# Loads of the first stage in another order, six value buffers for dilation 16, memory's values on chip, and a join in two levels

## What was changed

It has four parts. In the first stage the first half of panel 1 is loaded ahead of tile 3 of x; GpSimd scales tile 1; ACT and DVE split panel 1 before they square and average the rows; panel 2 is loaded and split earlier. In dilation 16 the values have six buffers in place of three, and the biases of the second tile of dilation 1 are loaded into four of them when they are free. Memory's values stay in a buffer on chip in place of a store and a load through DRAM. For dilation 1 the sums of PV are read from PSUM by the join itself, the second tile's from two banks of the recurrence; the second tile's join first joins the two other dilations, then that with dilation 1.

```diff
-        normed_out = sb("normed_out", [P, 2, BANK])
-        plain_out = keep["plain_out"]
+        plain_out, normed_out = (keep["v_mem"][:, n].rearrange("p (s c) -> p s c", s=2) for n in range(2))
...
         split_at = {}
-        for c in range(1, len(panels)):
+        for c in range(2, len(panels)):
             for half in range(2):
-                split_at.setdefault(first_slot[c - 1] + half, []).append((c, half))
+                split_at.setdefault((1 if c == 2 else first_slot[c - 1]) + half, []).append((c, half))
...
             load_x(1)
+            load_half(1, 0)
             load_x_t(3)
-            load_panel(1)
+            load_half(1, 1)
...
+                if i == 0:
+                    load_panel(2)
...
-                if i in first_slot and first_slot.index(i) + 2 < len(panels):
+                if i and i in first_slot and first_slot.index(i) + 2 < len(panels):
                     load_panel(first_slot.index(i) + 2)
...
             pool.memset(ones, 1.0).then_inc(ones_set, 1)
+            pool.wait_ge(gains_landed, 32)
+            pool.wait_ge(x_t_landed[1], 16)
+            pool.tensor_tensor(x_t[:, 1], x_t[:, 1], gains[:, 0].unsqueeze(2).broadcast_to([P, KT, P]), ALU.mult
+                               ).then_inc(gained, 1)
...
             high_part(3)
+            for half in range(2):
+                high_weights(1, half)
...
-            for n in range(1, RING):
+            low_x(1)
+            for n in range(2, RING):
                 gain_and_low(n)
+            for half in range(2):
+                low_weights(1, half)
...
-                if i == REPLICATE - 1:
+                if i == 1:
...
+V_RING = 6
...
-        bias1_last = bias4[:].rearrange("p h c -> p (h c)")[:, 0:4 * P].rearrange("p (e k) -> p e k", k=2 * P)
+        bias1_late = [v16[:, n].rearrange("p (e k) -> p e k", k=2 * P) for n in (4, 5, 0, 1)]
...
-        v16 = sb("v16", [P, 3, AW])
+        v16 = sb("v16", [P, V_RING, AW])
...
-        mem_out = keep["plain_out"]
+        v_mem = keep["v_mem"]
...
+        def mem_out(e):
+
+            c, m = divmod(e, 2)
+            return v_mem[:, m, 0:BANK] if c == 2 else v_mem[:, m, BANK:]
...
-        SHARE = [place[32 + 7] + 6, place[32 + 15] + 1]
-        JOIN = [place[32 + 7] + 9, place[32 + 15] + 6]
+        LAST = place[UNITS - 1]
+        SHARE = [LAST - 5, LAST - 2, LAST + 1]
...
-                if r >= 3:
-                    sp.wait_ge(pv_done, 16 + r - 2)
-                sp.dma_start(v16[:, r % 3], v_by_16[:, r]).then_inc(v16_landed[r % 3], 16)
+                if r >= V_RING:
+                    sp.wait_ge(pv_done, 16 + r - V_RING + 1)
+                sp.dma_start(v16[:, r % V_RING], v_by_16[:, r]).then_inc(v16_landed[r % V_RING], 16)
...
-                    if place[16 + r - 3] + 5 == s:
+                    if s == (place[4 + 2 * (r - 3)] if r < V_RING else place[16 + r - V_RING] + 5):
...
-                    if s == (place[20 + 2 * j] if j < 4 else place[6 + 2 * (j - 4)] if j < 7 else place[28]):
+                    if s == (place[22 + j] + 1 if j < 4 else place[31] + (1, 2, 4, 6)[j - 4]):
...
             for q in range(4):
-                if q == 3:
-                    sp.wait_ge(score_read, reads(place[UNITS - 1]))
                 sp.dma_start(quarter(raw, q), quarter(io["w_out"][0], q)).then_inc(ahead["panel"][q], 16)
             for t in range(OWN_TILES):
                 sp.wait_ge(others_landed[t], 32)
 
             for s in range(2):
-                sp.wait_ge(mem_stored[s], 16 * 2 * MEM_TILES)
+                sp.wait_ge(mem_stored[s], 16 * MEM_TILES)
...
-                    for t in range(OWN_TILES):
-                        if SHARE[t] <= s < SHARE[t] + 3:
-                            share(t, s - SHARE[t])
-                    if s in JOIN:
-                        join(JOIN.index(s))
+                    if s == LAST - 5:
+                        first_gaps()
+                    if s == LAST - 4:
+                        first_shares()
+                    if s == LAST - 3:
+                        scale_first()
+                    if s == LAST - 2:
+                        pair_gaps()
+                        add_first()
+                    if s == LAST - 1:
+                        sum_pair()
+                    if s == LAST:
+                        scale_first_own()
+                    if s == LAST + 1:
+                        last_gaps()
+                        add_pair()
+                    if s == LAST + 2:
+                        last_shares()
+                        scale_pair()
+                        join_first()
+                    if s == LAST + 3:
+                        join_last(0)
+                    if s == LAST + 5:
+                        join_last(1)
                     memory(s)
...
-            def join(t):
-                dve.wait_ge(sums_read, 5 + t)
-                dve.tensor_tensor(scaled[2].rearrange("p (h e) -> p h e", e=HD), o1[:, t, :, 0:HD],
-                                  gap[:, t, 2].unsqueeze(2).broadcast_to([P, HEADS, HD]), ALU.mult).then_inc(own_scaled, 1)
-                dve.wait_ge(own_scaled, 3 * t + 3)
-                dve.tensor_tensor(y[:, t, 0:AW], scaled[1], scaled[2], ALU.add).then_inc(joined, 1)
-                dve.wait_ge(joined, t + 1)
...
+            def scale_first_own():
+                dve.wait_ge(pv_done, 32 + HEADS)
+                dve.tensor_tensor(scaled[2].rearrange("p (h e) -> p h e", e=HD), o_acc.rearrange("p (h e) -> p h e", e=HD),
+                                  gap[:, 0, 2].unsqueeze(2).broadcast_to([P, HEADS, HD]), ALU.mult).then_inc(own_scaled, 1)
+
+            def join_first():
+                dve.wait_ge(own_scaled, 3)
+                dve.tensor_tensor(y[:, 0, 0:AW], scaled[1], scaled[2], ALU.add).then_inc(joined, 1)
+
...
+            def pair_gaps():
+
+
+                dve.wait_ge(others_landed[1], 32)
+                minus_max = [others[1][:, i, :, HD] for i in range(2)]
+                dve.tensor_tensor(least[:, 1], minus_max[0], minus_max[1], ALU.min).then_inc(join_chain, 1)
+                dve.wait_ge(join_chain, 6)
+                for i in range(2):
+                    x = dve.tensor_tensor(gap[:, 1, i], least[:, 1], minus_max[i], ALU.subtract)
+                x.then_inc(gap_ready, 1)
+
+            def sum_pair():
+                dve.wait_ge(gap_exped, 2)
+                for i in range(2):
+                    x = dve.tensor_tensor(shares[:, 1, i], gap[:, 1, i], others[1][:, i, :, HD + 1], ALU.mult)
+                x.then_inc(join_chain, 1)
+                dve.wait_ge(join_chain, 7)
+                dve.tensor_tensor(norm[:, 1], shares[:, 1, 0], shares[:, 1, 1], ALU.add).then_inc(join_chain, 1)
+
+            def add_pair():
+                dve.wait_ge(pair_scaled, 2)
+                dve.wait_ge(own_scaled, 2)
+                dve.tensor_tensor(scaled[0].rearrange("p (h e) -> p h e", e=HD), others[1][:, 0, :, 0:HD],
+                                  others[1][:, 1, :, 0:HD], ALU.add).then_inc(own_scaled, 1)
+
+            def last_gaps():
+
+
+                dve.wait_ge(weighed, UNITS)
+                dve.tensor_tensor(least_all[:], least[:, 1], o1[:, 1, :, 0], ALU.min).then_inc(join_chain, 1)
+                dve.wait_ge(join_chain, 9)
+                dve.tensor_tensor(late_gap[:, 0], least_all[:], least[:, 1], ALU.subtract)
+                dve.tensor_tensor(late_gap[:, 1], least_all[:], o1[:, 1, :, 0], ALU.subtract).then_inc(gap_ready, 1)
+
+            def last_shares():
+                dve.wait_ge(gap_exped, 3)
+                dve.wait_ge(join_chain, 8)
+                dve.tensor_tensor(shares[:, 1, 0], late_gap[:, 0], norm[:, 1], ALU.mult)
+                dve.tensor_tensor(shares[:, 1, 1], late_gap[:, 1], o1[:, 1, :, 1], ALU.mult).then_inc(join_chain, 1)
+                dve.wait_ge(join_chain, 10)
+                dve.tensor_tensor(inverse[:, 0], shares[:, 1, 0], shares[:, 1, 1], ALU.add).then_inc(join_chain, 1)
+                dve.wait_ge(join_chain, 11)
+                dve.reciprocal(inverse[:, 0], inverse[:, 0]).then_inc(join_chain, 1)
+                dve.wait_ge(join_chain, 12)
+                dve.tensor_tensor(late_gap[:], late_gap[:], inverse[:].broadcast_to([P, 2, HEADS]), ALU.mult
+                                  ).then_inc(shares_ready, 1)
+
+            def scale_pair():
+                dve.wait_ge(shares_ready, 2)
+                dve.wait_ge(own_scaled, 4)
+                pair = scaled[0].rearrange("p (h e) -> p h e", e=HD)
+                dve.tensor_tensor(pair, pair, late_gap[:, 0].unsqueeze(2).broadcast_to([P, HEADS, HD]), ALU.mult
+                                  ).then_inc(own_scaled, 1)
+
+            def join_last(half):
+
+                heads, cols = slice(half * 4, half * 4 + 4), slice(half * 4 * HD, (half + 1) * 4 * HD)
+                dve.wait_ge(pv_done, UNITS - 4 + 4 * half)
+                dve.wait_ge(joined, 1)
```

(83 more changed lines are left out.)

86 lines of the change are left out of this document (53 added, 33 removed).

## The program it belongs to

```python
h = rms_norm(x, norm1_g[l])
z = h @ w_in[l]
qa, ka, va, qh, fh, ih, gh = jnp.split(z, cuts, axis=-1)
...
for window, dilation in DILATED_PATTERNS:      # (128, 1), (512, 4), (2048, 16)
    o_b, lse_b = dilated_branch(qa, ka, va, window, dilation, slopes)
...
wts = jax.nn.softmax(jnp.stack(lses, axis=0), axis=0)
ya = jnp.sum(wts[..., None] * jnp.stack(outs, axis=0), axis=0).reshape(B_, S_, ATT_W)
oh = hgrn2_recurrence(qh, fh, ih, lower_bounds)
yh = rms_norm(oh, hg_onorm_g) * jax.nn.silu(gh)
x = x + jnp.concatenate([ya, yh], axis=-1) @ w_out[l]
...
km, vm = jnp.split(rms_norm(mem, mem_norm_g[l]) @ w_mkv[l], 2, axis=-1)
om = softmax(qm @ km.T / 16) @ vm              # 4 heads of 256 over 256 memory rows
x = x + om @ w_mo[l]
x = x + jnp.square(jax.nn.relu(rms_norm(x, norm3_g[l]) @ w_ff1[l])) @ w_ff2[l]
```

## The kernel as it stood

| what | value |
| --- | --- |
| median of 3 runs | 870.27 us (869.25 to 881.95) |
| the profiled execution | 871.78 us |
| its span, slowest core (core 4) | 870.0 us |
| spans of the 8 cores | 860.2 to 870.0 us |
| PE busy | 821.4 us, 94% of the span |
| DVE, ACT, POOL busy | 517.4, 455.5, 69.2 us |
| DMA | 149.86 MB, mean 172 GB/s |
| first stage, mixing, last stage (core 4) | up to about 439 us, 439 to 589 us, from 589 us |

### One profiled run, no edit

The page is one execution under the profiler, slowest core; times in us unless marked ns, Lnnn a source line. Parts: engine busy times, 40 slices in busy tenths (PEclk is TensorE's granted clock), DMA queues, the critical chain, the costliest instruction groups (busy, mean ns, idle before and its releaser), DMA issues. The chain is left out here.

```text
span 870.0 us, 12447 instructions; the slowest of 8 cores (860.2 to 870.0 us)
## 1 busy us (share of the span) xinstructions
PE 821.4 (94%) x4570; PEld 691.8 (80%) x4570; DVE 517.4 (59%) x931; ACT 455.5 (52%) x775; POOL 69.2 (8%) x89
## 2 busy tenths in 40 slices
PE   4789999999999999999979897988999999999998
PEld 3568988788888888888868765777877898989896
DVE  4385665735774376636467667566766674636462
ACT  3574444646654566554336774554563564535350
POOL 0000100001100110200044152010000000000000
PEclk9989999999999999999999999998999999999999
DMA  7757247454343544224379888558642356455551
GB/s 217 236 194 266 97 154 242 162 179 170 143 157 119 176 146 145 97 98 164 102 163 249 173 232 221 129 182 266 217 166 103 119 195 207 180 199 188 194 194 49
DMA packets 44028, 149.86 MB, mean 172 GB/s; under 512 B 10304, under 2 KB 10688, under 8 KB 33856
## 3 DMA queue, kind: packets, MB, share of 16 engines
q1 hardware_dynamic: 37920, 138.05, 50.2%
q10 hardware_dynamic: 6048, 11.01, 3.4%
HBM read 135.90 MB, written 13.14 MB: 171 GB/s over the span
## 5 line engine op out<-in xcount | busy, mean ns | idle before, releaser
L2285 DVE TENSOR_TENSOR fin_w_lo<-raw,fin_w_hi 128x2048 fp32r<-128x2048 f32 x42 | 95.7, 2290 | 61.2 <-ACT fin_w_hi L2195 61.1
L2195 ACT ACTIVATE fin_w_hi<-raw 128x2048 fp32r<-128x2048 f32 x42 | 79.9, 1909 | 46.0 <-PE fin_total L2601 29.6
L804 PE MATMUL ctx_acc<-ctx_w_hi,keep_a_hi 128*128 128x512 f32 x208 | 82.5, 397 | 15.3 <-DVE ctx_w_lo L652 12.3
L634 DVE TENSOR_TENSOR ctx_w_lo<-raw,ctx_w_hi 128x2048 fp32r<-128x2048 f32 x27 | 61.9, 2291 | 55.4 <-ACT ctx_w_hi L476 55.3
L804 PE MATMUL ctx_acc<-ctx_w_lo,keep_a_hi 128*128 128x512 f32 x208 | 81.9, 394 | 0.0
L804 PE MATMUL ctx_acc<-ctx_w_hi,keep_a_lo 128*128 128x512 f32 x208 | 81.8, 393 | 0.0
L804 PE MATMUL ctx_acc<-ctx_w_hi,ctx_a_hi 128*128 128x512 f32 x200 | 77.9, 389 | 0.0
L804 PE MATMUL ctx_acc<-ctx_w_hi,ctx_a_lo 128*128 128x512 f32 x200 | 77.8, 389 | 0.0
L804 PE MATMUL ctx_acc<-ctx_w_lo,ctx_a_hi 128*128 128x512 f32 x200 | 77.8, 389 | 0.0
L2578 PE MATMUL fin_acc<-fin_a_hi,fin_w_hi 128*128 128x256 f32 x240 | 67.3, 280 | 0.2 <-ACT fin_z L2263 0.2
L2578 PE MATMUL fin_acc<-fin_a_hi,fin_w_lo 128*128 128x256 f32 x240 | 67.0, 279 | 0.0
(11 more groups left out here) (318 smaller groups left out, 1959.8 us busy)
## 6 DMA issues: line engine op xcount, KB each, us to landing
raw<-in_w_in SPq DMA_DIRECT2D x36, 1024.0 KB, 5.7
raw<-in_w_ff SPq DMA_DIRECT2D x32, 1024.0 KB, 5.3
keep_y<-in_x_rows SPq DMA_DIRECT2D x16, 512.0 KB, 8.4
ctx_x_t<-in_x_t SPq DMA_DIRECT2D x15, 512.0 KB, 7.1
mix_m_w_raw<-in_w_mkv SPq DMA_DIRECT2D x14, 512.0 KB, 7.2
raw<-k_rows SPq DMA_DIRECT2D x23, 256.0 KB, 5.5
mix_v<-v_rows SPq DMA_DIRECT2D x20, 256.0 KB, 6.5
k_rows<-ctx_normed_out ACTq DMA_DIRECT2D x16, 256.0 KB, 2.9
```

What stands on the lines that cost most here:

```text
L634: dve.tensor_tensor(w_lo[c % 2][half], raw[:, half], w_hi[c % 2][half].bitcast(F32), ALU.subtract).then_inc(w_ready[half], 1)
L804: mm = pe.matmul(out, left, right, start=(k == 0 and j == 0), stop=(k == KT - 1 and j == 2))
L2195: act.activation(w_hi[:, c % 2, half], raw[:, half], ACT.Copy).then_inc(w_hi_ready[half], 1)
L2285: dve.tensor_tensor(w_lo[:, c % 2, half], raw[:, half], w_hi[:, c % 2, half].bitcast(F32), ALU.subtract).then_inc(w_ready[half], 1)
```

## Timing with the edit

New time over old: 0.9905, so faster.

The changed kernel took 870.28 us, median of 6 executions (860.44 to 888.32), and the kernel before, on the same chip, 876.11 us (869.07 to 890.76). In half the executions of each, and in the profiled one of the changed kernel, some cores were granted a lower clock throughout, so every ratio uses the other executions alone, every mean span further down uses the cores with a mean granted clock above 0.98, and the rows of the changed kernel are those of a second timing. The ratio is 0.9905, 95% interval 0.9883 to 0.9928. On the 870.27 us of before that is 862.0 us, 8.3 us faster. The forecast was 14.3 us faster, 856 us, with a range of 850 to 865 us; its sum was 14.7 us. 862.0 us lies in the range, the plain median of 870.28 us above it.

What follows compares the result with a forecast made beforehand. PE is busy 94% of the span, so only its waits at three places can be won: 8.5 + 3.0 + 3.2 = 14.7 us off 870.3 us gives 855.6 us, stated as 856 us, range 850 to 865 us.

Steps and rivals of the forecast that it cites:

- the first stage: Start of the kernel: PE's wait for panel 1 and the low clock behind it go, 8.5 us won after new waits.
- the stretch behind it at a granted clock of 0.61: The 7 us behind PE's wait for panel 1: the low clock costs 2.7 us and should go with the wait.
- The 1.0 us set aside for new waits: First stage: 1.0 us lost to new waits for panel 2, which has to be ready some 8 us sooner.
- the 0.9 us for the later panels: First stage: of 2.8 us in two waits for later panels, about 0.9 us (panel 2) should go.
- dilation 16's: Dilation 16: PE waits 3.2 us for value tiles from DRAM; six buffers allow earlier loads, 3.0 us won.
- The 1.5 us of idle time without a releaser: Dilation 16, same line as the value-tile wait: 1.5 us more of PE waiting, not counted in the 3.0 us.
- The barrier's term: Barrier between mixing and the last stage: without the stores PE's 5.7 us wait falls to some 2.5 us, 3.2 us won.
- part of a wait taken away comes back later: Whole kernel: part of a wait removed early often returns later, so 855.6 us was stated as 856 us.
- The clock behind the barrier: Start of the last stage: the clock of 0.54 stays as it is, since a gap stays; nothing counted.
- The rival: Slots 5 and 6: ACT holds PE, clock falls, biases come late; about 872 us, no chance of its own given.

## Afterwards

### Why the prediction was right or wrong

The kernel became 8.3 us faster (ratio 0.9905, interval 0.9883 to 0.9928, on 870.27 us), and the prediction had said 14.3 us. It took the sum of three terms. The direction and two of the terms held; the third was not found in the mean span of the cores.

**The main cause of the gain is the first stage.** The prediction said that PE's wait for weight panel 1 (5.9 us on core 4; 4.6 us in the mean of the eight cores) would go, and with it the stretch behind it at a granted clock of 0.61; less 1 us of new waits, 8.5 us. The kernel before with the new first stage alone has no such wait, has a clock of 1.00 from 43 to 50 us, and its cores are 7.5 us shorter in the mean (858.2 against 865.7 us), of the 9 to 10 us that the whole change brings. In the mean of its cores the mixing stage starts 7.6 us sooner; PE waits 5.8 us less in the first stage (3.4 us, where it was 9.2), and is 6 us less at the lower clock level of 1.2 GHz (7.3 to 1.3 us before 200 us), of which at most half, 3.0 us, is time won. The term was right but for its size. Panel 1's price had been read from core 4 alone, where it was 1.3 us above the mean. The 1.0 us set aside for new waits was too little and so were the 0.9 us for the later panels, and in a profile of the changed kernel the two nearly cancel: its waits for later panels fell by 1.9 us in the mean (3.5 to 1.6), and 1.7 us came elsewhere, for the second tile's low part (0.9 us more) and at the suffix products (0.8 us more).

**The step that failed is dilation 16's.** The prediction took PE's 3.2 us of waiting for value tiles from DRAM, on core 4, and counted 3.0 us for six buffers. With three buffers put back, the changed kernel's cores had a mean span of 856.0 us against 855.9 us with six: nothing, within about 1 us, the standard error of the two means together. Its slowest core took 2.7 us longer in the mean of three executions; the one that has a trace has no wait for values on any core and a mixing stage of 143.4 us (144.6 and 143.1 us with six buffers), and its slowest core had started the mixing late, at 437.8 us. So the rows don't give these 2.7 us to the buffers, though so few executions can't exclude a gain there. The wait stood in before on core 4 (3.2 us), and with 0.2 to 1.5 us on three others, but on none of cores 0 to 3, which makes 0.7 us in the mean; and core 0, without it, was 869.4 us long where core 4 was 870.0. A wait on one core of eight can be worth no more to the kernel than that core's lead over the next, here 0.6 us. Three buffers don't bring the wait about by themselves: with them no core of the changed kernel waited for value tiles, and of the kernel with the new first stage alone one core did (3.2 us), which was 3.3 us shorter than the slowest. What brought it about on these cores is open. The 1.5 us of idle time without a releaser at the same line were rightly not counted: they are there in every kernel that ran.

**The barrier's term was right in what it forecast, and less was left of it in the time.** The prediction said that the last store of memory's values holds the barrier between mixing and the last stage (opening 4.4 us after the store's issue), that without it the join holds it, and that the wait falls from 5.7 to 2.5 us. It fell to 2.3 us: 0.9 us of the join's tail and 1.3 us from the join's end to the next stage's first instruction. The stores are what held it: with them put back into the changed kernel, the wait is 4.0 to 5.4 us and the cores are 4.1 us longer (860.0 against 855.9 us). Both the stores and the long join have to go: with the stores gone but the old join kept, the wait is still 4.3 us. But beyond the first stage the other parts together brought only some 2 us (858.2 to 855.9 us on the chip where both were timed), where the barrier's wait alone shrank by 3.05 us in the mean (5.35 to 2.3). So 1 us or somewhat more was given back. The rows show where it may have gone: the first tile's join now starts 14 to 15 us before PE's last product instead of 9.5, and DVE waits there 0.5 to 2.2 us for branches that have not landed, which holds PE for up to 1.6 us; the last stage's first wait of PE, for the low part of its input, grew by 0.7 us; and the time at the lower clock between 200 and 560 us rose from 1.7 us to 5.1 and 2.6 us in the two profiles, at most half of it lost. These are readings of rows and not of a run that takes them away, so this part is argued and not shown. The prediction's remark that part of a wait taken away comes back later is true here, but its own sum had only 0.4 us for it beyond the 1.0 us in the first stage.

**The clock behind the barrier** the prediction left as it was, at 0.54 over 5 us, since a gap stays. A gap stayed, and the clock behind it was still low, for a shorter time: from 560 to 700 us PE had 5.5 us at the lower level in the mean, where it had 9.8 us. More than half of that difference was no time won, since in the kernel before 1.4 to 4.2 us of the low stretch passed while PE stood at the barrier. Behind the opening it was 7.0 us before and 5.0 and 5.4 us in the two profiles, worth at most 1 us, and the last stage did not get shorter: 281.5 us in the mean before, 281.9 us in both profiles of the changed kernel. So leaving this term at nothing cost the forecast little.

**The rival**, that ACT would hold PE behind panel 1's high part and the clock would fall there again, so that the time is 872 us, did not come about: in the two profiles of the changed kernel no core's PE waits between 22 and 71 us, the stretch of panel 1 and of panel 2's start, and on the slowest core the clock is 1.00 from 36 to 50 us. Nor did the biases that lie in the value buffers come late: no row has DVE wait for them.

In sum: 8.5 forecast and 7.5 measured, 3.0 forecast and 0 measured, 3.2 forecast and 2.3 left after what was given back, the measured ones in the mean of the cores; that is 9.8 us, and the time of the slowest core fell by 8.3 us.

### What to carry to other kernels

A wait is worth to the time of a program on several cores only what it costs the cores that end last: read it on all cores, and in more than one profile, before it is counted. The longest core of one profile carries its own accidents, here 3.2 us of DMA wait that four other cores did not have, one of them within 0.6 us of it. Of a barrier write down everything that opens it: here the last store (3.5 to 5.1 us from its issue, by core), the last engine's tail (2.8 us with the old join, 0.9 with the new) and 1.3 to 1.5 us for the barrier itself; taking away only the one that comes last wins no more than its lead over the next. And a piece of work moved earlier meets its own loads earlier; look up when those land. Last, give a stretch of low clock only the time in which its engine works: in the kernel before, 1.4 to 4.2 us of the stretch at the barrier cost nothing, because PE stood still in them.

### What the runs showed that was not expected

The spans of the eight cores fall into pairs. Within each pair (0 and 1, 2 and 3, 4 and 5, 6 and 7) one core is longer than the other, by 6 to 8 us in the profile of before and in the one of the changed kernel shown above, and by 3 to 7 us in those of the two kernels between, and which one it is changes from execution to execution. Cores 4 to 7 of the changed kernel's profile:

```profile
core 4: 855.3 us, clock 0.990
core 5: 862.0 us, clock 0.992
core 6: 860.4 us, clock 0.991
core 7: 853.9 us, clock 0.993
```

Over all executions, for the pairs of which both cores count in the mean span, the median of the shorter core on the first chip was 862.4 us before and 852.1 us changed, of the longer 868.0 and 860.3 us; on the second chip 861.0 and 851.7 us, 866.4 and 857.7 us. The granted clocks don't tell the two apart. The difference arises in the first stage: in the same profile the longer cores start the mixing at 433.6 to 435.4 us and the shorter at 427.9 to 428.4 us, and wait 1.7 to 3.4 us for the later weight panels against 0 to 1.2 us. As the time of the kernel is that of the slowest core, it is mostly that of a longer partner, so what makes the partner longer is worth looking for. The cause was not shown. The Trainium skill, page "HBM Reference", section "Specifications (TRN2)", says that the two NeuronCores of a domain share its bandwidth; if these pairs are such pairs, the pattern agrees with it, but no run here took the load off one partner to see.

Also unexpected: four stores put back in the last units of mixing make the loads of the first tile's branches land later. DVE waited 2.2 to 4.5 us for them with the stores and 0.5 to 2.2 us without. Whether they meet in a queue or in the DRAM was not tested.
